# Sums of squares moved, T3 and T4 built later, and the last chunk of the feed-forward layers scaled before its product

### Which function is being tuned?

```python
def rms_norm(x, g):
    xf = x.astype(jnp.float32)
    y = xf * lax.rsqrt(jnp.mean(xf * xf, axis=-1, keepdims=True) + RMS_EPS)
    return (y * g.astype(jnp.float32)).astype(x.dtype)

def swiglu(h, w_gate, w_up, w_down):
    return (jax.nn.silu(h @ w_gate) * (h @ w_up)) @ w_down
...
        n = rms_norm(h, ffn1_norm[l])
        h = h + 0.5 * swiglu(n, ffn1_w_gate[l], ffn1_w_up[l], ffn1_w_down[l])
```

### What was edited?

The sums of squares are issued at other places among TensorE's products: inside the first steps of f = 0 (in place of some fillers), inside the output projections ahead of f = 1 and 3, and inside the last down chunk ahead of f = 2. For f > 0, T3 and T4 of the tiles 1 to 3 are built after all operands instead of between them. In the output projections DVE adds to X ahead of its weight splits. In the last chunk of each layer (hidden tiles 14 to 21) the tile after Silu is multiplied by RT once more, and the output of the down product is then added to X from PSUM in one instruction; before, it was multiplied by RT into a tile first.

```diff
-            if f and i:
-                act_third(e, q, f, i - 1)
+            if f and i == 1:
+                act_third(e, q, f, 0)
...
             if f:
-                act_third(e, q, f, 3)
+                for i in range(1, 4):
+                    act_third(e, q, f, i)
...
-            if f and i:
-                dve_third(e, q, f, i - 1)
+            if f and i == 1:
+                dve_third(e, q, f, 0)
...
-            if f and i > 1:
-                dve_third_low(e, q, f, i - 2)
...
             if part == 0 and f:
-                dve_third(e, q, f, 3)
-                dve_third_low(e, q, f, 2)
+                for i in range(1, 4):
+                    dve_third(e, q, f, i)
+                    dve_third_low(e, q, f, i - 1)
...
         def pe_sums_after(e, q, f, step):
-            if f == 1 and step in (("down", 2, DT - 2), ("down", 2, DT - 1)):
-                pe_square_sums(e, q, 2, TMP, step[2] - 2, opens=step[2] == DT - 2)
-            if step == ("p", 0, 1):
-                if f == 0:
-                    q.wait_ge("sq", 1)
-                    pe_square_sums(e, q, f, None, 0, opens=True)
-                    for k in range(1, 3):
-                        pe_square_sums(e, q, f, TMP, k)
-                elif f != 2:
-                    q.wait_ge("acc", ACC_BASE[FFN[f][5]] + 3)
-                    pe_square_sums(e, q, f, None, 0, opens=True)
-            if step == ("p", 0, 5):
-                if f == 2:
-                    q.wait_ge("acc", acc_after(4, 3))
-                    q.wait_ge("meta_acc", 1)
-                    pe_square_sums(e, q, f, None, 0)
-                if f == 0:
-                    pe_square_sums(e, q, f, TMP, 3)
-                pe_square_sums(e, q, f, TMP, 6 if f == 2 else 4)
+            if f == 1 and step == ("down", 2, 4):
+                q.wait_ge("acc", acc_after(4, 3))
+                q.wait_ge("meta_acc", 1)
+                pe_square_sums(e, q, 2, None, 0, opens=True)
+            if f == 1 and step[:2] == ("down", 2) and step[2] in (6, 7):
+                pe_square_sums(e, q, 2, TMP, step[2] - 2)
+            if f == 0 and step == ("p", 0, 5):
+                pe_square_sums(e, q, f, TMP, 2)
+                pe_square_sums(e, q, f, TMP, 3)
+            if f > 0 and step == ("p", 0, 5):
+                pe_square_sums(e, q, f, TMP, 6)
             if step == ("p", 0, 2):
-                for k in range(7 if f == 2 else 5, DT):
-                    pe_square_sums(e, q, f, TMP, k)
+                pe_square_sums(e, q, f, TMP, 7)
+
+        def pe_sums_inside(e, q, s, k):
+            if s == 1 and k == 2:
+                pe_sums_opened(e, q, 0)
+                pe_filler(e, q, 1)
+            if s == 1 and k == 3:
+                pe_square_sums(e, q, 0, TMP, 1)
+                pe_filler(e, q, 1)
+            if s == 2 and k > 0:
+                pe_square_sums(e, q, 0, TMP, 3 + k)
+                if k > 1:
+                    pe_filler(e, q, 1)
...
                 if n == 0 and s in (1, 2):
-                    if f == 0 and k > (1 if s == 1 else 0):
-                        pe_filler(e, q, 2 if s == 1 else 1)
+                    if f == 0:
+                        pe_sums_inside(e, q, s, k)
...
+        def dve_again(e, q, f, j):
+            R, t = FFN[f][0], tmp_pair(FFN[f][0], j)
+            cols = slice(0, L) if R is FULL else slice(NM, L)
+            q.wait_ge("silu", FT // 2 * f + j + 1)
+            by = RT[:, cols].unsqueeze(1).broadcast_to([128, 2, cols.stop - cols.start])
+            e.tensor_tensor(t, t, by, ALU.mult).then_inc(S["h2"], 1)
...
         def dve_down(e, q, f, c, m):
             R, s = FFN[f][0], FFN[f][5]
-            done, t = 24 * f + 8 * c + m + 1, down_tile(c, m)
+            t, src = down_tile(m), pcols(pair_of["down", f, c, m][0], R)
             q.wait_ge("w_used", DONE["down", f, c, m])
-            q.wait_ge("rt", ROOTS[s])
-            e.tensor_tensor(tcols(t, R), pcols(pair_of["down", f, c, m][0], R), tcols(RT, R), ALU.mult).then_inc(S["d_t"], 1)
+            if c < 2:
+                q.wait_ge("rt", ROOTS[s])
+                e.tensor_tensor(tcols(t, R), src, tcols(RT, R), ALU.mult).then_inc(S["d_t"], 1)
+                src = tcols(t, R)
...
-            e.scalar_tensor_tensor(out=tcols(X[:, m, :], R), in0=tcols(t, R), scalar=0.5, in1=tcols(X[:, m, :], R),
+            e.scalar_tensor_tensor(out=tcols(X[:, m, :], R), in0=src, scalar=0.5, in1=tcols(X[:, m, :], R),
                                    op0=ALU.mult, op1=ALU.add).then_inc(S["added"], 1)
...
                 if kind == "p" and y == 7:
                     if x >= 2 and x % 2 == 0:
                         dve_low_hidden(e, q, f, x - 1)
+                    if x % 2 and x > CHUNKS[2][0]:
+                        dve_again(e, q, f, x // 2)
...
         def dve_end(e, q):
...
-                t = TMPU[:, 1, end_half(x)]
-                e.tensor_tensor(t, PS[:, 2 * LAST_PAIR + x, 0:256], RT[:, end_half(x)], ALU.mult).then_inc(S["d_t"], 1)
-                q.wait_ge("d_t", 96 + x)
-                e.scalar_tensor_tensor(out=X[:, DT - 1, end_half(x)], in0=t, scalar=0.5,
+                e.scalar_tensor_tensor(out=X[:, DT - 1, end_half(x)], in0=PS[:, 2 * LAST_PAIR + x, 0:256], scalar=0.5,
...
         def pe_out(e, q, name, halves, ready):
             for m in range(parted, DT):
                 pe_product(e, q, (name, m), [((name, m), DT)], halves, REAL, "w_used", ready if m == 0 else None)
+                f = 1 if name == "w_out" else 3
+                if m == 5:
+                    pe_sums_opened(e, q, f)
+                for k in range(ADDED_BY_POOL[f][-1] + 1, 6):
+                    if m == 7 if k == 5 else m == 6:
+                        pe_square_sums(e, q, f, TMP, k)
...
         def dve_out(e, q, name, f, first):
             dve_negative(e, q, f)
             for m in range(DT):
+                q.wait_ge("w_used", DONE[name, m])
+                e.tensor_tensor(X[:, m, NM:L], PS[:, out_bank(name, m), 0:SEQ], X[:, m, NM:L],
+                                ALU.add).then_inc(S["w_added"], 1)
                 if name != "w_out":
                     dve_split(e, q, U[name, m] + 2)
                 if name == "w_out" or m == DT - 1:
                     dve_split(e, q, U[name, m] + 3)
-                q.wait_ge("w_used", DONE[name, m])
-                e.tensor_tensor(X[:, m, NM:L], PS[:, out_bank(name, m), 0:SEQ], X[:, m, NM:L],
-                                ALU.add).then_inc(S["w_added"], 1)
                 dve_operands(e, q, f, m)
```

More of the change, by code:

```diff
@@ L281 @@
     ["load", "cst", "eps", "small", "gate_up", "rows", "stored", "summed", "neg", "g12", "t1f", "t2f", "t3f", "t4f", "t_hi", "t_lo", "t3_hi", "t3_lo", "t4_hi", "t4_lo", "rsq", "filled",
-     "r1", "r2", "r5", "c11", "c12", "c22", "e0", "e1", "d_t"]
+     "r1", "r2", "r5", "c11", "c12", "c22", "e0", "e1", "d_t", "h2"]
     + [f"x{k}" for k in range(DT)] + [f"w_in{i}" for i in range(NR + NX)]
@@ L690, in down_pair, with down_read @@
             return DOWN_PAIRS[f][m] if c == 2 else (3, (n - 1) % 3, (n + 1) % 3)[m % 3]
+        def down_read(f, c, m):
+            return ("added", 24 * f + 8 * c + m + 1) if c == 2 else ("d_t", 16 * f + 8 * c + m + 1)
         def ffn_banks(f, released):
@@ L709, in ffn_banks @@
                     pair_of["down", f, x, y] = (pair, (released[2 * pair], released[2 * pair + 1]))
-                    released[2 * pair] = released[2 * pair + 1] = ("d_t", 24 * f + 8 * x + y + 1)
+                    released[2 * pair] = released[2 * pair + 1] = down_read(f, x, y)
         released = {bank: ("load", 0) for bank in range(8)}
@@ L1222, in pe_square_sums @@
             if opens:
-                q.wait_ge(*free[1])
+                q.wait_ge(*(free[1] if f < 3 else ("w_added", DT + 5)))
             for t in ((4, 3) if f == 2 else (s,)):
@@ L1239, in pe_square_sums, with pe_sums_opened @@
                     last.then_inc(S["rsq"], 1)
-        def pe_sums_after(e, q, f, step):
-            if f == 1 and step in (("down", 2, DT - 2), ("down", 2, DT - 1)):
-                pe_square_sums(e, q, 2, TMP, step[2] - 2, opens=step[2] == DT - 2)
-            if step == ("p", 0, 1):
-                if f == 0:
-                    q.wait_ge("sq", 1)
-                    pe_square_sums(e, q, f, None, 0, opens=True)
-                    for k in range(1, 3):
-                        pe_square_sums(e, q, f, TMP, k)
-                elif f != 2:
-                    q.wait_ge("acc", ACC_BASE[FFN[f][5]] + 3)
-                    pe_square_sums(e, q, f, None, 0, opens=True)
-            if step == ("p", 0, 5):
-                if f == 2:
-                    q.wait_ge("acc", acc_after(4, 3))
-                    q.wait_ge("meta_acc", 1)
-                    pe_square_sums(e, q, f, None, 0)
-                if f == 0:
-                    pe_square_sums(e, q, f, TMP, 3)
-                pe_square_sums(e, q, f, TMP, 6 if f == 2 else 4)
-            if step == ("p", 0, 2):
```

(30 more changed lines are left out.)

### What does the profiler show before the change?

How to read it: one execution, slowest core, us unless ns; L and a number is a source line. 1 busy time by engine, 2 the same in 40 slices (tenths; PEclk the granted TensorE clock), 3 DMA queues, 4 the chain that set the end, 5 groups by cost and what they waited for, 6 DMA issues and landing times.

```text
span 2486.8 us, 49060 instructions
## 1 busy us (share of the span) xinstructions
PE 2440.2 (98%) x20460; PEld 2245.9 (90%) x20460; DVE 1705.4 (69%) x2926; ACT 1081.3 (43%) x1959; POOL 98.2 (4%) x108
## 2 busy tenths in 40 slices
PE   9999999999999999999999999999989999999998
PEld 7999999996887989898999999898867888989896
DVE  6878675646656879688879684242976445879694
ACT  5444343334434535356535253112874324535352
POOL 0000001000320000001000002000000000000001
PEclk8999999999999999998999999999999999999999
DMA  4233333220001333332233333232212333233322
GB/s 148 85 107 102 102 95 90 81 80 11 4 13 44 103 111 98 107 103 85 73 115 106 99 93 97 71 93 76 55 48 76 92 96 101 100 102 103 102 90 72
DMA packets 72379, 213.01 MB, mean 86 GB/s; under 512 B 12796, under 2 KB 20028, under 8 KB 72032
## 3 DMA queue, kind: packets, MB, share of 16 engines
q1 hardware_dynamic: 70496, 209.03, 26.7%
q0 software_dynamic: 480, 0.73, 0.1%
q10 hardware_dynamic: 1184, 0.12, 0.0%
HBM read 207.61 MB, written 2.20 MB: 84 GB/s over the span
## 4 chain that ended last, share of the span: by engine, by line
PE 87%; DVE 7%; ACT 4%; issue 2%; DVEq 0%; POOL 0%; ACTq 0%; POOLq 0%
PE PS L863 21%; PE PS L1398 20%; PE PS L1355 11%; PE PS L1356 11%; PE PS L1357 11%; DVE WL L948 1%; PE PS L1233 1%; ACT WH L936 1%; PE PS L1706 1%; PE PS L1707 1%; PE PS L1705 1%; PE PS L1319 1%; PE PS L2256 1%; DVE P L2888 1%; PE PS L2825 1%
## 5 line engine op out<-in xcount | busy, mean ns | idle before, releaser
L1355 PE MATMUL PS<-OPH,WH 128*128 128x256 f32 (+1 forms) x2112 | 606.4, 287 | 3.1 <-DVE OPL L1105 2.7
L1357 PE MATMUL PS<-OPH,WL 128*128 128x256 f32 (+1 forms) x2112 | 601.8, 285 | 0.0
L1356 PE MATMUL PS<-OPL,WH 128*128 128x256 f32 (+1 forms) x2112 | 600.2, 284 | 0.0
L936 ACT ACTIVATE WH<-WR 128x1024 fp32r<-128x1024 f32 (+2 forms) x277 | 275.5, 995 | 564.0 <-PE PS L863 272.6
L948 DVE TENSOR_TENSOR WL<-WR,WH 128x1024 fp32r<-128x1024 f32 (+2 forms) x277 | 318.7, 1151 | 191.1 <-ACT WH L936 191.0
L1355 PEld LDWEIGHTS PS<-OPH,WH 128*128 128x128 f32 x2112 | 403.5, 191 | 6.5 <-DVE OPL L1105 3.0
L1356 PEld LDWEIGHTS PS<-OPL,WH 128*128 128x128 f32 x2112 | 403.5, 191 | 2.1 <-issue 1.7
L1357 PEld LDWEIGHTS PS<-OPH,WL 128*128 128x128 f32 x2112 | 402.7, 191 | 0.0
L936 ACT ACTIVATE WH<-SUMS 128x512 fp32r<-128x512 f32 x352 | 211.1, 623 | 229.8 <-DVE SUMS L974 186.6
L948 DVE TENSOR_TENSOR WL<-SUMS,WH 128x512 fp32r<-128x512 f32 x352 | 234.1, 684 | 21.5 <-ACT WH L936 21.2
L863 PE MATMUL PS<-NHI,WH 128*128 128x264 f32 (+2 forms) x960 | 234.5, 309 | 1.5 <-ACT TMP L2623 1.0
(11 more groups left out here) (472 smaller groups left out, 4670.3 us busy)
## 6 DMA issues: line engine op xcount, KB each, us to landing
WR<-in_ffn_up SPq DMA_DIRECT2D x64, 512.0 KB, 3.9
WR<-in_ffn_down SPq DMA_DIRECT2D x64, 512.0 KB, 3.7
WR<-in_ffn_gate SPq DMA_DIRECT2D x56, 512.0 KB, 3.7
WR_MORE<-in_ffn_gate SPq DMA_DIRECT2D x32, 512.0 KB, 4.5
WR_MORE<-in_ffn_up SPq DMA_DIRECT2D x24, 512.0 KB, 4.4
WR<-in_ffn_down SPq DMA_DIRECT2D x32, 384.0 KB, 3.3
WR<-in_w_gate SPq DMA_DIRECT2D x24, 512.0 KB, 3.6
WR<-in_w_out SPq DMA_DIRECT2D x16, 512.0 KB, 3.6
```

What stands on the lines that cost most here:

```text
L936: e.activation(split_unit(i)[0][:, 0:w], src, ACT.Copy).then_inc(S["w_hi"], 1)
L1355: e.matmul(o, wh[:, at:at + 128], hi, start=k == 0 and s in (1, 2, 5), stop=False, skip_group_check=True)
L1356: e.matmul(o, wh[:, at:at + 128], lo, start=False, stop=False, skip_group_check=True)
L1357: last = e.matmul(o, wl[:, at:at + 128], hi, start=False, stop=k == 3, skip_group_check=True)
```

### How long did it take before?

| | us |
|---|---|
| median of 3 runs (2489.54 to 2491.67) | 2490.89 |
| the profiled execution | 2488.78 |
| span of the profiled execution | 2486.8 |
| PE busy (98%) | 2440.2 |
| DVE busy (69%) | 1705.4 |
| ACT busy (43%) | 1081.3 |
| POOL busy (4%) | 98.2 |
| mean granted TensorE clock | 0.984 |
| chain that ended last | PE 87%, DVE 7%, ACT 4%, issue 2% |

### What did the forecast say?

It took TensorE to run below its rate at the four feed-forward layers' starts, from sums and late operands. Gains of 4, 5, 3, 3 and 0.5, stated as 15 us, less 3 us charged, net 12: 2479 us, range 2467 to 2490.

### Did it help?

The kernel now needs 0.53% more time.

The changed kernel takes 2502.53 us (median of 4 runs, 2499.61 to 2505.49), against 2490.22 us for the kernel before: a ratio of 1.0053, with a 95% interval of 1.004 to 1.0066. It is slower by 12 to 13 us. The profiled execution took 2505.49 us, at the upper end of its runs.

A forecast was written before the change was run, and what follows sets the result against it.

The forecast's parts named there:

- The sums of squares: Layer starts: one-column blocks spread over earlier products and waits; layer gains, including earlier operands, 4, 5, 3 and 3 us.
- Late T3 and T4: Layer starts: T3 and T4 moved behind the operands, where DVE is nearly full, so the blocks count only in part.
- DVE's 30 of 35 busy microseconds: Start of the second layer: DVE busy 30.16 of 35 us, with splits, T3 and T4 ahead of the last addition.
- The second multiplication by the inverse root: Last chunk's inner tiles: four more DVE multiplications, 4.9 us per layer against 3.4 us spare; charged 3 us in all.
- the 0.5 forecast: End of the kernel: 0.5 us won where two multiplications that read PSUM go.
- The addition to X ahead of the weight split: Start of the second layer: addition put first so operands come earlier; 5 us there, together with its sums.
- The way to be slower that the prediction named: DVE limits all four layers' inner steps, some 4 us each; sums stall TensorE at low clock: 2497 us; slower 0.08.

### Why was the prediction wrong?

I forecast 2479 us, and the kernel takes 2502.5, 12.3 us more than before. The loss has no single seat. Four parts of the change each put work or a wait on the path, and each, undone alone in the changed kernel, brought 4 to 8 us back. Timed against the kernel before on the same chip, the kernel was 4.6 us slower with the sums ahead of f = 2 put back, 5.7 with the last chunk scaled behind its product again, 7.3 with T3 and T4 made between the operands again, and 8.4 with the sums taken out of the output projections again. The single differences are good to some 3 to 4 us, but the stretches of the traces agree: by them the four parts cost 6.5, 5.3, 7.4 and 5.2 us. Together these are some 23 to 24 us, and what the change won elsewhere (by the same reckoning some 11 to 13 us, 8.2 of them at the start of f = 1) doesn't cover them. The sum is a reckoning, since the four weren't undone together.

- Late T3 and T4. The prediction moved them to where DVE is nearly full and for that counted only part of the sums' blocks as won. That is right in direction and far too small: late T3 and T4 don't diminish a win, they cost 3.0, 2.1 and 2.2 us at the starts of f = 1, 2 and 3 (measured with them made early again). The step that failed: I read DVE's 30 of 35 busy microseconds at the start of f = 1 as an engine without time between the operands. In the 30 us ahead of that stretch it was busy 18.9 us, and at f = 3 of the changed kernel it stood idle 1.4 to 3.0 us ahead of seven of the eight additions to X, waiting for TensorE; with T3 and T4 made early again it still stood idle 2.1 us ahead of the last one. Moved behind the last operand, they delay the splits and sums of weights that every later step needs.
- The sums of squares. The prediction counted the blocks of one-column sums on the path as won in part, by spreading them over earlier products and waits: 4 us in the first layer, part of 5 in the second, 3 in the third, and 3 in the fourth, which no row stood behind. (With 0.5 us at the end its terms add up to 15.5 us, not 15.) This is the step that cost most, some 12 us by the traces. In the output projections and in the last down chunk TensorE has no waits to fill: the three blocks in an output projection took 0.8 us each and made the projection ahead of f = 1 2.6 us longer; at f = 3 they pushed the last addition to X back by 1.8 us and the layer's first step by 2.6 us, while in their old place they cost almost nothing (with them back the start of f = 3 grew by 0.4 us only, because TensorE waits there for DVE anyway). Ahead of f = 2 the block came before its input: it stood 3.2 us for POOL's additions, ran at the low clock (4.0 us), and the products behind it lost about 2.7 us more (14.06 us for 48 matmuls against 2 x 5.70). The last down chunk of f = 1 grew by 10.2 us and the start of f = 2 shrank by 5.2 only. The low clock was there in the kernel before too, behind the block in its old place, and lost as much (some 6.8 us of full clock in either kernel); new against it are the waits (3.2 us for POOL, and 1.1 us for a copy by ACT at the start of f = 2). I had looked at when TensorE would be free of the block, not at when POOL would be done. Nor did the first layer give the 4 us that I counted: its head went from 117.2 to 116.3 us, within what that stretch varies in kernels with the same code there (114.8 to 119.7).
- The second multiplication by the inverse root. The prediction priced four more multiplications at 4.9 us, where DVE has 3.4 us left, and charged 1.5 us in each of the layers f = 1 and 3 and nothing in the other two. The mechanism was right and the size off: the stretches with the inner tiles grew by 1.1, 2.1, 1.1 and 2.1 us, 6.5 us instead of 3, and came back in full when the multiplication was taken out. I took DVE's spare time as usable to the last microsecond; with the multiplications DVE was busy 56.5 of 59.3 us, and its waits for ACT's weight splits didn't vanish (2.8 us there, 3.3 before). The end won 0.7 us, near the 0.5 forecast.
- The addition to X ahead of the weight split. The prediction gave the second layer 5 us, for this and part of its block of sums. The start of f = 1 did get 5.2 us shorter (90.0 to 84.8), and 8.2 us with T3 and T4 made early as well. Putting the sums back out of the output projection left it at 84.4, so by elimination the addition's place did it; it wasn't run alone. The traces fit: the last addition came 6.4 us behind TensorE's first step of the layer, and now 0.6 us ahead of it. Part of the win is the clock, granted at 0.90 in those 35 us instead of 0.80; how much of the 5.2 us that makes wasn't separated. At f = 3, where the addition waits for TensorE, it won nothing: 83.3 us with early T3 and T4 against 83.5 before.
- The way to be slower that the prediction named (DVE as the limit in the inner tiles, and sums that stall TensorE at a low clock) was a real one, at 2497 us. It left out T3 and T4 and the output projections.

One theory of mine from the comparison of the two traces fell: TensorE's longest new wait was for ACT's copy of the first product, queued behind T3 and T4. With that copy moved ahead the kernel took 2503.8 us, as slow as without; TensorE then waited for the next copy, 11.2 us instead of 8.3. The copy only showed the wait, DVE's late work made it.

### What carries over to other kernels?

A block of work that is moved off one wait lands on another engine's schedule: before moving it, look at when its input is done and whether the engine idles in the new place, not only at what it delays in the old. An engine that is nearly full on average may still have gaps just ahead of a wait for another engine, and work that fits into them is better left there. When the trace shows a new wait for an instruction, look at what stands ahead of it in its engine's program and what that waited for; here moving the instruction ahead only moved the wait.

### What did the runs show of the hardware?

After TensorE had stood 3.2 us for POOL, the granted clock was 0.71 on average in the 7.3 us that hold the wait and the block, and 0.79 in the 14 us behind: one-column matmuls took 0.222 us each against 0.105 at full clock, the level of 1.2 instead of 2.4 GHz, so behind a wait of 3.2 us some 4.8 us more were lost than at full clock (4.00 against 1.9 us for the block, 14.06 against 11.4 for the products). A wait wasn't needed for it: in the kernel before, TensorE was busy throughout the 25 us from 1160 to 1185 us, which begin inside a block of 34 one-column matmuls (4.52 us), and the clock granted there was 0.73. The addition to X (128x512) took 686 to 688 ns with PSUM as its source, and 692 ns from SBUF. The RWKV scan, unchanged, took 122.7, 126.8 and 125.1 us in three executions, so a difference of some microseconds between single spans of this kernel says little, while stretches that TensorE or DVE fills repeat to 0.1 us.
